# Summing each block of expert rows tile by tile between the weight pieces, instead of two tiles at a time

### What is the reference?

```python
def hier_moe(x, w_group, w_expert, w_gate, w_up, w_down):
    ...  # router: one of 4 groups, 2 of its 8 experts for each token
    token = jnp.repeat(jnp.arange(n_tok), M_TOPK)
    order = jnp.argsort(expert)
    tok_sorted = token[order]
    sizes = jnp.bincount(expert, length=M_EXPERTS).astype(jnp.int32)
    xs = xt[tok_sorted]
    hid = jax.nn.silu(lax.ragged_dot(xs, w_gate, sizes)) * lax.ragged_dot(xs, w_up, sizes)
    ys = lax.ragged_dot(hid, w_down, sizes) * weight.reshape(-1)[order][:, None].astype(x.dtype)
    return jax.ops.segment_sum(ys, tok_sorted, num_segments=n_tok).reshape(b, s, d)

# in each of the two layers of the first block
y = hier_moe(h, moe_w_group[i], moe_w_expert[i], moe_w_gate[i], moe_w_up[i], moe_w_down[i])
h = layer_norm(alpha * h + y, ln_g[i, 1], ln_b[i, 1])
```

### Which lines change?

`combine` now does one tile at a time, with its own wait for the add that frees its banks. Within block b tile 0 of block b-1 is summed after the first gate piece, tile 1 after the second, tile 2 after the third (the first up piece), and tile 3 after the hidden values are turned. VectorE adds tiles 0, 1 and 2 ahead of the block's hidden values, and tile 3 behind the copy of the next block's rows.

```diff
--- before.py
+++ after.py
@@ -1310,23 +1310,23 @@
                         ins = pe.matmul(out(slice(64 * h, 64 * h + 64)), xsT[:, j, :], piece[:, i, 256 * h:256 * h + 256], start=j == 0, stop=j == ND - 1)
                 ins.then_inc(used[s][c], 1)
 
-            def combine(b, second, last=False):
-
-                if second or later(b):
-                    wait_then_tick(pe, added, 4 * b + 2 * second, tick_pe)
-                if not second:
+            def combine(b, t, last=False):
+
+                if t == 0:
                     wait_then_tick(pe, parts_made, 3 * b + 4, tick_pe)
-                for t in (2 * second, 2 * second + 1):
-                    for h in range(2):
-                        ins = pe.matmul(sums(t)[:, h, :], sel[:, t * P:(t + 1) * P], ys[:, h, :], start=True, stop=True)
-                    ins.then_inc(cl.summed if last and second else combined, 1)
+                if t >= 2 or later(b):
+                    wait_then_tick(pe, added, 4 * b + t - 1, tick_pe)
+                for h in range(2):
+                    ins = pe.matmul(sums(t)[:, h, :], sel[:, t * P:(t + 1) * P], ys[:, h, :], start=True, stop=True)
+                ins.then_inc(cl.summed if last and t >= 2 else combined, 1)
 
             def body(s, times, b, ahead=False):
+                before = [lambda t=t: combine(b - 1, t) for t in range(NT)] if later(b) else [lambda: None] * NT
                 wait_then_tick(pe, xsT_kept, b + 1, tick_pe)
                 for c in range(4):
                     gate_up(s, times, c, ahead)
-                    if c == 1 and later(b):
-                        combine(b - 1, 0)
+                    if c < 3:
+                        before[c]()
 
                 wait_then_tick(pe, rows_in, b * 16 + 32, tick_pe)
                 wait_then_tick(pe, silued, b + 1, tick_pe)
@@ -1335,8 +1335,7 @@
                 for c in range(2):
                     ins = pe.transpose(k.ps[:, UP_BANK, c * P:(c + 1) * P], hid_of_tile[:, c, :], k.ident)
                 ins.then_inc(hid_turned, 1)
-                if later(b):
-                    combine(b - 1, 1)
+                before[3]()
                 wait_then_tick(pe, hidT_kept, b + 1, tick_pe)
                 for j in range(4):
                     if j % 2 == 0:
@@ -1354,8 +1353,8 @@
                 body(s, 1, WEIGHT_SETS + s, ahead=s == 0)
             for_each_block(pe, n, body, 2)
 
-            for second in range(2):
-                combine(n + (EXPERTS - 2), second, last=True)
+            for t in range(NT):
+                combine(n + (EXPERTS - 2), t, last=True)
 
         @block.scalar
         def _(act):
@@ -1401,7 +1400,7 @@
             def body(s, times, b):
                 behind = not (isinstance(b, int) and b == 0)
                 if behind:
-                    for t in range(2):
+                    for t in range(3):
                         add(b - 1, t)
                 dve.wait_ge(silued, b + 1)
                 dve.wait_ge(used[s][3], times + 1)
@@ -1412,8 +1411,7 @@
                 dve.wait_ge(rows_turned, b + 2)
                 dve.tensor_copy(xsT[:, :, :].rearrange("p (c i) s -> p c (i s)", c=2), turned).then_inc(xsT_kept, 1)
                 if behind:
-                    for t in range(2, NT):
-                        add(b - 1, t)
+                    add(b - 1, 3)
                 dve.tensor_scalar(sel[:, :], iota[:, :], slot[:, 1, :], None, ALU.is_equal).then_inc(parts_made, 1)
                 for h in range(2):
                     high, low = slice(64 * h, 64 * h + 64), slice(64 - 64 * h, P - 64 * h)
```

### What did one profiled run look like?

One profiled execution on the slowest core, in us unless ns is written; L12 is line 12 of the kernel. 1 busy time (PEld: TensorE's weight loads), 2 busy tenths in 40 slices (PEclk: granted clock), 3 DMA queues, 4 the chain that ended last, 5 costly groups with the idle time before them and its releaser, 6 DMA issues. The chain is left out here.

```text
span 2653.3 us, 38393 instructions
## 1 busy us (share of the span) xinstructions
PE 2539.0 (96%) x15014; PEld 1825.5 (69%) x15014; DVE 1494.4 (56%) x2090; ACT 788.1 (30%) x1269; POOL 118.5 (4%) x238
## 2 busy tenths in 40 slices
PE   8997999999799979999996999999999999999999
PEld 7675555555576655555554877888888877888887
DVE  4755555555645555555556666555533576555542
ACT  3531111110245411111112444434333444444421
POOL 0000110110000001101100010000000010000000
PEclk9997999999899989999998999999999999999999
DMA  6339999999431199999996212223232223122231
GB/s 170 78 148 363 417 419 419 418 419 419 166 111 64 41 366 417 418 419 419 419 419 266 99 64 96 80 92 99 96 127 95 88 64 111 64 95 96 96 127 56
DMA packets 168107, 559.79 MB, mean 211 GB/s; under 512 B 17360, under 2 KB 100880, under 8 KB 118322
## 3 DMA queue, kind: packets, MB, share of 16 engines
q1 hardware_dynamic: 162546, 549.68, 53.8%
q0 software_dynamic: 5440, 8.41, 0.9%
HBM read 561.17 MB, written 6.29 MB: 214 GB/s over the span
## 5 line engine op out<-in xcount | busy, mean ns | idle before, releaser
L1399 DVE TENSOR_TENSOR resid<-resid,ps 128x1024 f32<-128x1024 f32 x252 | 295.7, 1215 | 144.5 <-PE ps L1321 144.5
L231 PE MATMUL ps<-l_h_hi,l_w_hi 128*128 128x512 f32 x896 | 352.9, 394 | 0.0
L232 PE MATMUL ps<-l_h_lo,l_w_hi 128*128 128x512 f32 x896 | 348.8, 389 | 0.0
L233 PE MATMUL ps<-l_h_hi,l_w_lo 128*128 128x512 f32 x896 | 348.7, 389 | 0.0
L2886 DVE TENSOR_TENSOR l_w_lo<-l_raw,l_w_hi 128x2048 fp32r<-128x2048 f32 x76 | 174.1, 2293 | 270.2 <-ACT l_w_hi L2631 269.9
L1310 PE MATMUL ps<-first_weights,moe_xsT 128*64 128x256 f32 x2688 | 308.9, 381 | 7.0 <-DMA first_weights<-in_moe_w_gate 6.9
L1310 PEld LDWEIGHTS ps<-first_weights,moe_xsT 128*64 128x64 f32 x2688 | 192.7, 137 | 130.2 <-issue 51.7
L2631 ACT ACTIVATE l_w_hi<-l_raw 128x2048 fp32r<-128x2048 f32 x76 | 145.6, 1918 | 179.5 <-PE ps L233 168.6
L231 PEld LDWEIGHTS ps<-l_h_hi,l_w_hi 128*128 128x128 f32 x896 | 168.2, 188 | 37.4 <-issue 2.9
L233 PEld LDWEIGHTS ps<-l_h_hi,l_w_lo 128*128 128x128 f32 x896 | 168.2, 188 | 35.4
L232 PEld LDWEIGHTS ps<-l_h_lo,l_w_hi 128*128 128x128 f32 x896 | 168.3, 188 | 35.3 <-issue 1.4
(11 more groups left out here) (605 smaller groups left out, 4586.5 us busy)
## 6 DMA issues: line engine op xcount, KB each, us to landing
first_weights<-in_moe_w_up SPq DMA_DIRECT2D x84, 1024.0 KB, 23.4
first_weights<-in_moe_w_down SPq DMA_DIRECT2D x84, 1024.0 KB, 22.7
first_weights<-in_moe_w_gate SPq DMA_DIRECT2D x84, 1024.0 KB, 22.6
first_ring<-in_moe_w_up SPq DMA_DIRECT2D x44, 1024.0 KB, 21.7
first_ring<-in_moe_w_down SPq DMA_DIRECT2D x44, 1024.0 KB, 21.1
l_raw<-in_ffn_up SPq DMA_DIRECT2D x44, 1024.0 KB, 5.1
first_ring<-in_moe_w_gate SPq DMA_DIRECT2D x40, 1024.0 KB, 23.2
l_raw<-in_w_in SPq DMA_DIRECT2D x22, 1024.0 KB, 5.1
```

The costliest lines, as they stand in the source:

```text
L231: pe.matmul(out, stationary[0], moving[0], start=first, stop=False)
L232: pe.matmul(out, stationary[0], moving[1], start=False, stop=False)
L233: return pe.matmul(out, stationary[1], moving[0], start=False, stop=last)
L1399: dve.tensor_tensor(row, row, sums(t), ALU.add).then_inc(added, 1)
```

### What were the times without the change?

| | before |
|---|---|
| median of 3 runs | 2651.63 us (2650.09 to 2655.12) |
| the profiled execution's own time | 2655.12 us |
| span in the profile | 2653.3 us |
| TensorE busy | 2539.0 us (96%) |
| VectorE busy | 1494.4 us (56%) |
| ScalarE busy | 788.1 us (30%) |
| mean granted TensorE clock | 0.978 |
| expert blocks of layer 0, first and last `combine` matmul | 249.1 to 690.9 us, 32 blocks |
| expert blocks of layer 1, first and last `combine` matmul | 993.3 to 1435.7 us, 32 blocks |

### Did it help?

Slower: a run takes 3.5% more time than it did.

| | before | after |
|---|---|---|
| median | 2652.86 us (2650.09 to 2655.12) | 2746.32 us (2745.47 to 2747.15) |
| span in the profile | 2653.3 us | 2748.6 us |
| one block of layer 0 near 500 us | 13.90 us | 15.69 us |
| TensorE busy | 96% | 94% |
| TensorE waiting for expert weights, both layers | 11.3 us | none shown |

The medians are of four runs each. The changed kernel takes 1.0353 times as long, with a 95% interval of 1.0335 to 1.0371: slower by 93 us. The rise was forecast at 65 us, with 2738 us as the upper end of the range. The granted TensorE clock was 1.00 (its level of 2.4 GHz) in the expert blocks of both kernels (250 to 690 us before, 250 to 730 us after), so it has no part in this.

The account below looks back on a forecast made before the run. TensorE, busy nearly all the time in the expert layers with DMA close behind, was the bound. 0.6 + 0.56 - 0.1 + 0.2 = 1.26 us a block, 39 us in 31 blocks, less 5.7: 67 us in two layers, 2718 us, range 2690 to 2738.

Parts of the forecast that it names:

- The stall on `ys`: At tile 0's sum, after 16 gate matmuls in each block: TensorE waits for `ys`, a new stall of 0.6 us a block.
- The moved tile: Tile 2's two matmuls cost 0.56 us a block among gate and up matmuls, and save 0.1 where they left.
- The parted tiles: Tiles 0 and 1 parted in each block: one more switch between matmul shapes, up to 0.26 us, taken as 0.2.
- The hidden values and the adds: On VectorE in each block: the adds of tiles still end before the hidden values need it.
- The slack of DMA: In an expert layer: the 5.7 us of waiting for weights is absorbed, leaving 33 of 39 us a layer.

### Why the direction was right and the size too small

**The main cause.** The kernel went from 2652.9 to 2746.3 us (ratio 1.0353, interval 1.0335 to 1.0371) where 2718 us and at most 2738 were forecast. The way, slower, was right, and each of the three costs that were forecast is there, but two were put too low and a fourth was left out. The kernel became 93 us slower because each of its expert blocks, 32 in each of two layers, took 15.69 us on TensorE instead of 13.90, with the same matmuls in it. That engine was busy nearly all the time in these layers, so 1.79 us a block went straight into the time, less some 6.5 us a layer that the kernel before had lost by late weights: 30 blocks rose by 471.4 - 424.2 = 47.2 us, where 30 x 1.79 is 53.7. Four parts make up the 1.79 us, each measured by a kernel made to differ in that part.

| part | forecast, us a block | measured, us a block |
|---|---|---|
| first sum before `ys` is ready | 0.6 | 0.53 |
| tile 2 moved in among the gate and up matmuls | 0.56 - 0.1 = 0.46 | 0.71 |
| tile 1 parted from tile 0 | 0.2 | 0.36 |
| order of two waits ahead of the first sum | not seen | 0.22 |
| sum | 1.26 | 1.82 (whole change: 1.79) |

Of what the forecast lacked, 0.25 us a block are the price of the moved tile, 0.22 the order of the waits and 0.16 the parting, less 0.07 by which the stall was put too high.

**The stall on `ys`: right.** The forecast took the time at which `ys` is ready from the last block of the layer, 2.23 us behind the recorded end of the down matmuls, and set it against 16 gate matmuls. With the first two tiles of the kernel before summed behind the first gate piece and nothing else changed, TensorE idled 0.50 us in each block, the first sum began 2.23 us behind that end again, the block grew by 0.53 us, and the kernel took 1.0066 times as long.

**The moved tile: right in kind, too small.** That the place it left saves little was right: the down matmuls wait 0.29 us for the copied hidden values there, and that stretch fell by only 0.13 us. The price in the new place was the step that failed. It was taken as half of what four sums together cost (1.12 / 2 = 0.56 us), which halves the passage between the two kinds of matmul too. A tile that stands alone pays the whole passage: its two sums take 0.67 us, and the gate and up matmuls that it cuts in two take 3.75 us where they took 3.61, together 0.81 us. With tile 2 of the kernel before alone moved to its new place, the stretch from gate to turning grew by 0.83 us and the block by 0.71.

**The parted tiles: right in kind, too small.** 0.2 us was a guess under an upper bound of 0.26 us (1.12 - 3.48 / 4 makes 0.25). That bound was itself wrong, since it counted only what the four sums took beyond their columns, and not the 0.14 us that the gate and up matmuls take more when they are cut in two. In the kernel before with tile 1 alone parted from tile 0 the block grew by 0.36 us. The rows add up to it: four sums take 1.12 us and two 0.67, so two more take 0.45 and 0.22 us come with each group of sums; 0.22 + 0.14 = 0.36.

**What the passage is.** Two more waits a block in the kernel before, between the pieces, added nothing (13.91 us), so the waits are not what costs. Two odd matmuls put into the kernel before, both with 64 moving columns in the format of the gate matmuls, told the width apart: the one with a stationary operand 64 wide added 0.11 us and the one 128 wide 0.53 us, of which the longer loads of the wider operand can be at most 0.10. Gate and up matmuls have 64 columns in the stationary operand (128*64 in the rows), the sums 128 (128*128). The sums also differ in number format (VectorE writes `ys` as fp32r); the odd matmuls show that the width is enough for the cost, and not whether the format adds to it. TensorE's weight loads (PEld) in the changed kernel show where the passage lies:

```profile
517.42 0.30 PEld L1320 LDWEIGHTS ps<-win_ys,win_sel 128*128 128x128 f32 x2 [0.39 <-issue]
518.09 1.49 PEld L1310 LDWEIGHTS ps<-first_ring,moe_xsT 128*64 128x64 f32 x16 [0.37 <-issue]
```

Among gate matmuls the loads run on with hardly a gap, under the matmuls before them. At a passage none is made for 0.37 to 0.39 us, and the first one starts together with the first matmul of the new kind. That is about when the last of the old kind is recorded to end: 515.55 + 1.95 = 517.50 us, against a start at 517.42. The Trainium skill, page TensorEngine Tiling (Array Packing), section Key Properties, says that changing the tiling mode drains TensorE. The trace here agrees, and the runs put the way in and out together at 0.36 to 0.42 us. The forecast had counted such passages by shape, but read their price off a row in which four matmuls shared one.

**What was not seen: the order of two waits.** The change puts the wait on `ys` ahead of the wait on the adds; before it was the other way round. The diff shows it, and the forecast put it at nothing without a word. Where the wait that ends last comes first, TensorE's queue has yet another wait, with the tick behind it (a semaphore that the queue counts up after every wait), to go through before the sum can start: 2.47 us behind the down matmuls instead of 2.23. With only the order put back in the changed kernel the time was 1.0309 times that of before instead of 1.0353, and the block fell from 15.69 to 15.47 us. The kernel before was free of it twice over: its order was the other, and `ys` had long been there. With tile 1 parted, where the order is the changed one but `ys` long there, the first sum came as early as before (3.55 us behind the first gate matmul against 3.56). Why the queue takes the time is inferred; the edit shows that the order costs 0.22 us.

**The hidden values and the adds: right.** VectorE's third add ended before the hidden values were wanted, as it sat idle for 0.67 us between them; the down matmuls' wait is on the copy that follows the turning, and there is no wait of TensorE on an add within the blocks.

**The slack of DMA: right in kind.** 5.7 us a layer, the waits for weights in the trace, were written off, and about 6.5 were. It matters more for small changes: tile 1 alone parted cost 0.36 us a block, 22 us in 62 blocks, and the time rose by 4 us only. How close DMA is can be estimated from rows: a block's weights are six loads of 1024.0 KB, and at the 418 GB/s of the kernel before they take about 15.0 us. That is more than the 13.90 us of TensorE. The kernel before lived on the sets of buffers filled ahead, and when this lead was used up, in the last four blocks of layer 0, a block took up to 15.6 us (from one first gate matmul to the next 668.74 - 653.11 = 15.63 us). The changed kernel's 15.69 us lie just above that. So, as an estimate from these figures, in a layer with many more blocks the same change would cost 0.1 to 0.7 us a block and not 1.79.

What stays open is how the passage divides into the way into the wide matmuls and the way out, since no kernel here has one without the other, and whether the number format has a part in it.

### What carries over to other kernels?

Count how often a TensorE that is busy all the time passes between stationary operands of different width, and price each insertion whole, by rows in which it stands alone, with the growth of the matmuls on either side. Work put "in between" to spread it out pays that passage once for every piece, so sums that nobody waits for are best kept together, behind work that covers the time in which their input is made, or where the engine would have waited anyhow. Where several waits stand ahead of an instruction, put the one that ends last at the end.

### What did the runs show of the hardware?

- A passage from 64-wide to 128-wide matmuls and back costs TensorE 0.36 us (a tile parted) to 0.42 us (0.53 against 0.11 for the odd matmuls). None of it stands as a wait of the matmuls, as their recorded ends cover it; it shows as the distance between the starts of rows, and as 0.37 to 0.39 us without a weight load at each change of width.
- A fulfilled wait with its tick costs nothing while matmuls run ahead of it (13.91 us a block with two more), and 0.22 to 0.24 us when it stands behind the wait that ends last (15.69 against 15.47 us a block).
- With TensorE at 15.69 us a block the weight loads land 8 us after issue, at 13.90 us a block 23 us: there DMA moved 418 GB/s, by which a block's weights take an estimated 15.0 us, more than TensorE needed, and the buffers filled ahead hid this for all but the last four blocks of a layer.
